# First norm of a transformer step: rows scaled inside the turning product, and constant products ahead of it

**Trace summary.** One profiled execution on the slowest core, in us unless ns is written; L12 is line 12 of the kernel. 1 busy time (PEld: TensorE's weight loads), 2 busy tenths in 40 slices (PEclk: granted clock), 3 DMA queues, 4 the chain that ended last, 5 costly groups with the idle time before them and its releaser, 6 DMA issues.

```text
span 950.2 us, 17215 instructions
## 1 busy us (share of the span) xinstructions
PE 897.2 (94%) x7051; PEld 855.9 (90%) x7051; DVE 577.5 (61%) x1115; ACT 421.0 (44%) x751; POOL 273.9 (29%) x161
## 2 busy tenths in 40 slices
PE   3999999999889999999999968899999999999997
PEld 3889999989888889888999958899999999999997
DVE  5582656557784445565545667785259884278842
ACT  5552443534453544445444445563235662155432
POOL 2442313222323223232333102225322225222351
PEclk9999999999998999999999979999999999999999
DMA  8323122121421221212114427774357774277522
GB/s 239 89 72 85 57 77 68 56 73 50 110 67 52 61 68 46 67 46 68 46 35 141 109 64 164 165 164 123 111 107 172 175 169 133 58 166 156 138 72 64
DMA packets 154293, 94.59 MB, mean 100 GB/s; under 512 B 4064, under 2 KB 145078, under 8 KB 154214
## 3 DMA queue, kind: packets, MB, share of 16 engines
q1 hardware_dynamic: 138246, 71.88, 26.9%
q0 software_dynamic: 9504, 17.31, 10.6%
q10 hardware_dynamic: 6464, 4.29, 1.7%
HBM read 71.87 MB, written 3.60 MB: 79 GB/s over the span
## 4 chain that ended last, share of the span: by engine, by line
PE 68%; DVE 15%; ACT 6%; DMA 6%; issue 3%; ACTq 1%; SPq 0%; POOL 0%; DVEq 0%; POOLq 0%
PE G L583 13%; PE G L585 12%; PE G L584 12%; PE X L845 3%; PE X L847 3%; PE X L848 3%; PE G L845 3%; PE G L847 3%; PE G L848 3%; DMA wraw<-in_w_up_dram 3%; PE X L752 2%; DVE qAT L1542 2%; DMA csum<-csum 2%; PE X L736 2%; PE X L723 1%
## 5 line engine op out<-in xcount | busy, mean ns | idle before, releaser
L583 PE MATMUL G<-h_hi,w_hi 128*128 128x272 f32 x1296 | 389.2, 300 | 6.7 <-DVE rv L1505 2.8
L585 PE MATMUL G<-h_hi,w_lo 128*128 128x272 f32 x1296 | 375.9, 290 | 0.0
L584 PE MATMUL G<-h_lo,w_hi 128*128 128x272 f32 x1296 | 374.6, 289 | 0.0
L532 POOL TENSOR_TENSOR w_lo<-wraw,w_hi 128x1024 fp32r<-128x1024 f32 x85 | 215.7, 2541 | 423.9 <-ACT w_hi L946 423.9
L583 PEld LDWEIGHTS G<-h_hi,w_hi 128*128 128x128 f32 x1296 | 245.3, 189 | 18.4 <-issue 13.8
L584 PEld LDWEIGHTS G<-h_lo,w_hi 128*128 128x128 f32 x1296 | 245.7, 190 | 0.6
L585 PEld LDWEIGHTS G<-h_hi,w_lo 128*128 128x128 f32 x1296 | 245.2, 189 | 0.0
L946 ACT ACTIVATE w_hi<-wraw 128x1024 fp32r<-128x1024 f32 x129 | 135.1, 1050 | 64.3 <-PE G L585 38.6
L1840 DVE TENSOR_TENSOR rs<-G,rv 128x544 f32<-128x544 f32 x24 | 17.4, 724 | 79.5 <-PE G L585 79.5
L1146 ACT ACTIVATE prob<-prob,nm 128x256 f32<-128x256 f32 (+2 forms) x80 | 36.7, 460 | 63.0 <-DVE sd L1574 63.0
L540 POOL DMA_DIRECT2D wraw<-csum x22 | 18.8, 857 | 158.6 <-DVE csum L1721 102.0
(11 more groups left out here) (299 smaller groups left out, 1826.4 us busy)
## 6 DMA issues: line engine op xcount, KB each, us to landing
wraw<-in_w_in_dram SPq DMA_DIRECT2D x53, 512.0 KB
wraw<-in_w_gate_dram SPq DMA_DIRECT2D x22, 512.0 KB
wraw<-in_w_up_dram SPq DMA_DIRECT2D x22, 512.0 KB
csum<-csum POOLq DMA_DIRECT2D x44, 256.0 KB, 6.2
wraw<-in_w_down_dram SPq DMA_DIRECT2D x16, 512.0 KB
wraw<-csum POOLq DMA_DIRECT2D x22, 256.0 KB, 3.5
wraw<-in_w_out_dram SPq DMA_DIRECT2D x8, 512.0 KB
wraw<-in_w_down_dram SPq DMA_DIRECT2D x8, 384.0 KB
```

The costliest lines, as they stand in the source:

```text
L532: pool.tensor_tensor(w_lo[:, slot, :, :], wraw[:, slot, :, :], w_hi[:, slot, :, :].bitcast(F32), ALU.subtract).then_inc(w_split, 1)
L583: pe.matmul(o, w_hi[:, slot, kc, :], b_hi[:, kc, cols], start=(kc == 0), stop=False)
L584: pe.matmul(o, w_hi[:, slot, kc, :], b_lo[:, kc, cols], start=False, stop=False)
L585: mm = pe.matmul(o, w_lo[:, slot, kc, :], b_hi[:, kc, cols], start=False, stop=(kc == last))
```

**Old kernel.**

- median of 3 runs: 950.14 us
- profiled execution, its own time: 951.9 us
- span of its profile: 950.2 us
- TensorE busy: 897.2 us (94%)
- TensorE weight loads busy (beside its products): 855.9 us (90%)
- VectorE busy: 577.5 us (61%)
- ScalarE busy: 421.0 us (44%)
- GpSimd busy: 273.9 us (29%)
- DMA moved: 94.59 MB, mean 100 GB/s

**Reference program.**

```python
def _rmsnorm(x, g):
    xf = x.astype(jnp.float32)
    y = xf * lax.rsqrt(jnp.mean(xf * xf, axis=-1, keepdims=True) + EPS)
    return (y * g.astype(jnp.float32)).astype(x.dtype)

h = _rmsnorm(x, g_mix[l])
qa, ka, va, qb, kb, vb, rb, a1, ga, gb = jnp.split(h @ w_in, SPLIT_POINTS, axis=-1)
...                                   # windowed attention and gated linear attention
x = _merge(x, oa, ob, rb, ga, gb, g_ob[l], w_out[l])
x = _ffn(x, g_ffn[l], w_gate[l], w_up[l], w_down[l])
```

**Patch.** The rows are no longer scaled. VectorE writes, for each block of tokens, a 128x128 (32x32) diagonal matrix with the roots, and TensorE multiplies the raw rows by it in a true float32 product in place of the transpose, so that one product turns and scales. The diagonals lie in the memory of `att`, which is written later. TensorE also gets 34 products of a constant matrix of ones with itself, whose result nobody reads: 24 once the second block of rows has landed and 10 once the fourth has, all ahead of the two small products that turn the parameters and spread the sinks. The turn of the parameters out of PSUM now stands behind the diagonals on VectorE.

```diff
--- before.py
+++ after.py
@@ -63,7 +63,6 @@
 SJ = NJ - 1
 
 ROWS_ACT, ROWS_DVE = (0, 2, 4), (1, 3)
-SCALE_ACT, SCALE_DVE = (0, 2), (1, 3, 4)
 
 
 
@@ -241,6 +240,7 @@
         vB = tensor(gla, "vB", [P, 2, NJ, DV])
         Ssmp = tensor(gla, "Ssmp", [P, 2, DV])
         Sfin = tensor(gla, "Sfin", [P, 2, DV])
+        root_diag = att
         gla.close()
 
 
@@ -342,8 +342,7 @@
         x_sq = sem("x_sq")
         x_sums = sem("x_sums")
         x_root = sem("x_root")
-        x_scaled_act = sem("x_scaled_act")
-        x_scaled_dve = sem("x_scaled_dve")
+        diag_ok = sem("diag_ok")
         x_turned = sem("x_turned")
         h_hi_ok = sem("h_hi_ok")
         h_ok = sem("h_ok")
@@ -586,8 +585,17 @@
                 return mm
 
 
+            def keep_busy(count):
+
+                for _ in range(count):
+                    pe.matmul(G[0][:, 640:640 + P], ones[:, :], ones[:, :], start=True, stop=True)
+
             pe.wait_ge(const_pool, 1)
             pe.wait_ge(const_dve, 1)
+            pe.wait_ge(in_x[1], 16)
+            keep_busy(24)
+            pe.wait_ge(in_x[3], 16)
+            keep_busy(10)
             pe.wait_ge(in_small, 16 * N_SMALL)
             pe.transpose(G[0][:, 0:24], prow[:, :], ident[0:24, 0:24])
             pe.matmul(G[0][:, 512:512 + HEADS_A], ones[0:1, :], srow[:, :], start=True, stop=True)\
@@ -596,14 +604,13 @@
 
 
             def turn_input(c):
-                if c % (KC // 2) == 0:
-                    pe.wait_ge(x_scaled_act, len(SCALE_ACT) * (1 + c // (KC // 2)))
-                    pe.wait_ge(x_scaled_dve, len(SCALE_DVE) * (1 + c // (KC // 2)))
                 if c >= 3:
                     pe.wait_ge(h_ok, c - 2)
                 for j, (t0, nt) in enumerate(TOK):
-                    mm = pe.transpose(TURNED[c % 3][:, t0:t0 + nt], xtok[0:nt, j, c * P:(c + 1) * P],
-                                      ident[0:nt, 0:nt])
+                    if c == 0:
+                        pe.wait_ge(diag_ok, j + 1)
+                    mm = pe.matmul(TURNED[c % 3][:, t0:t0 + nt], xtok[0:nt, j, c * P:(c + 1) * P],
+                                   root_diag[0:nt, j, 0:nt], start=True, stop=True)
                 mm.then_inc(x_turned, 1)
 
             for c in range(3):
@@ -1000,12 +1007,6 @@
             link(act.activation(rs[:, 0:NJ], rv[:, 0:NJ], ACT.Ln, scale=1.0 / D, bias=eps[:, :]))
             act.activation(rt[:, 0:NJ], rs[:, 0:NJ], ACT.Exp, scale=-0.5).then_inc(r_ok, 1)
             high_part(0)
-            act.wait_ge(x_root, 1)
-            for part in range(2):
-                for j in SCALE_ACT:
-                    x = xtok[0:TOK[j][1], j, part * D // 2:(part + 1) * D // 2]
-                    act.activation(x, x, ACT.Copy, scale=rt[0:TOK[j][1], j:j + 1])\
-                        .then_inc(x_scaled_act, 1)
             act.wait_ge(param_ok, 1)
             for c in range(KC):
                 if c in (3, 6):
@@ -1369,14 +1370,13 @@
             dve.wait_ge(r_ok, 1)
             link(dve.tensor_scalar(rv[:, 0:NJ], rv[:, 0:NJ], 1.0 / D, EPS, ALU.mult, ALU.add))
             refine(rv[:, 0:NJ], rt[:, 0:NJ], rs[:, 0:NJ], x_root)
+            dve.wait_ge(x_root, 1)
+            dve.wait_ge(const_pool, 1)
+            for j, (t0, nt) in enumerate(TOK):
+                dve.tensor_scalar(root_diag[0:nt, j, 0:nt], ident[0:nt, 0:nt], rt[0:nt, j:j + 1], None, ALU.mult)\
+                    .then_inc(diag_ok, 1)
             dve.wait_ge(setup_pe, 1)
             dve.tensor_copy(param[:, :], G[0][:, 0:24]).then_inc(param_ok, 1)
-            dve.wait_ge(x_root, 1)
-            for part in range(2):
-                for j in SCALE_DVE:
-                    x = xtok[0:TOK[j][1], j, part * D // 2:(part + 1) * D // 2]
-                    dve.tensor_scalar(x, x, rt[0:TOK[j][1], j:j + 1], None, ALU.mult).then_inc(x_scaled_dve, 1)
-
             dve.wait_ge(param_ok, 1)
             link(dve.tensor_scalar(param[:, G_Q:G_Q + 1], param[:, G_Q:G_Q + 1], HD ** -0.5, None, ALU.mult))
             link(dve.tensor_scalar(param[:, G_OB:G_OB + 2], param[:, G_OB:G_OB + 2], 0.25, None, ALU.mult))
```

**Forecast.** TensorE was taken as the bound, almost never idle once rows arrive. Turns from 17.7 us plus 16.2 us end the first tile at 33.9 against 31.2; about 2.5 us more gives 952.5 us, range 949.5 to 956.0.

**After the run.** The edit cost 0.62% of the run time.

| | before | after |
|---|---|---|
| median | 949.78 us (5 runs, 947.75 to 954.76) | 956.61 us (5 runs, 954.45 to 958.01) |
| ratio, 95% interval | | 1.0062 [1.0032, 1.0093] |
| profiled execution, its span | 951.9 us, 950.2 us | 955.5 us, 953.8 us |

The kernel is slower by 0.6%: 5.9 us by the ratio (3.0 to 8.8), 6.8 by the medians. It stays within 1%, and the forecast shift was 2.4 us. The median lies 0.6 us above the top of the range; the ratio gives 955.7 us, just inside it.

The account below looks back on a forecast made before the run.

Parts of the forecast that it names:

- later start of the turns: First turns on TensorE, held by the constants and two set-up products (0.5 us): start at 17.7 us, 2.2 us later than before.
- dearer turns: Five turns of a chunk as true products at full pace: 1.25 us with gaps, against 0.61 us before as transposes.
- what the full pace gives: From the turns' start all runs at full pace, where before TensorE ran at half until about 24.6 us; dearer turns take it.
- The step that failed: After the first normalised rows TensorE is almost never idle, so a shift of its start reaches the end nearly whole.
- The pace doubled: TensorE warm-up during the constants, begun at 6.05 us: half pace rises to full after 5 to 6 us.
- the 34 products: Constants on TensorE before the turns: 11 slow (5.5 us) and 23 fast (5.7 us), ending near 17.2 us.
- From there to the end of the first tile: Turns and tile products after the turns' start: 3.7 + 10.2 + 2.3 = 16.2 us, first tile ending at 33.9.
- The diagonals: Five small VectorE products replacing the scaling: 0.2 us each, so the turns could start at about 13 us.

**Why the prediction was only half right.**

The prediction was a loss of about 2.4 us (952.5, range 949.5 to 956.0), by a later start of the turns and by dearer turns (true float32 products in place of transposes) that eat what the full pace gives. The direction was right and the change stayed within 1%; the size was not: 5.9 us by the ratio (3.0 to 8.8), with a median of 956.61, just above the range. That the ratio gives 955.7 us, inside it, is luck: nothing in the range was meant for a loss after the first weight tile.

**The main cause.** The loss has two parts. 1.8 us stand at the end of the first weight tile: its successor starts at 32.96 us against 31.15. It is the dearer turns, less what the full pace gives back. The other part is about 4 us by the times. In the profiled executions what there is of it comes after 530 us, in the feed-forward part. It goes with the added TensorE instructions, even where they delay nothing: with 34 tiny products in TensorE's idle time, ended by 9.5 us and without delay to the first tile, the kernel before took 3.1 us more (0.9 to 5.3). Pure delays of 2.3 and 6.2 us, without a TensorE instruction, cost 1.8 and 6.2 us and nothing further.

By what path added instructions cost time so much later is open. Three things are shown beside it. The 16 KB blocks of the instruction queue are fetched at other times against the rest. In the profiled execution of the kernel after, one accumulating transfer near 700 us took 5.12 us against 3.27 before, TensorE waited 3.1 us instead of 1.4, and the granted clock was 0.66 in the 5 us around, where it had been 1.00; with tiny products in place of the constants the same step came (4.49 us, 0.70), with tiny products in the kernel before it did not. And the granted clock over the whole span was 0.985 or 0.986 in all five executions of the kernel after, against a mean of 0.989 before, which is worth an estimated 3.6 us; in the kernel before with true products for its turns, which also lost 3.8 us after the first tile, it was not lower. That one of these brings the other is not shown. The Trainium skill, page "Runtime: NRT & Kernel Launch", section "Instruction fetch mechanics", says that engines refill their instruction memory in 16 KiB blocks over a DMA queue and that crossing such a block is mostly hidden. The size of the packets here agrees (0.92 MB in 56); whether crossing a block costs anything, no run here shows by itself.

**The step that failed** is the one that summed only to the first tile, on the grounds that TensorE is almost never idle afterwards so that a shift reaches the end as it is. A shift does: the pure delays show it. But the change was more than a shift, and the sum had no term for what 108 more TensorE records do after the first tile, which came to about 4 us. The clearest witness is the kernel before with the full-width constants alone: its first tile ended 2.5 us earlier, and it was 1.7 us slower (0.1 to 3.3).

**The start of the turns** was forecast at 17.7 us and came at 16.10. The pace doubled 4.0 us after the first constant, not after 5 to 6, and the 34 products took 9.8 us, not 11.2. This term was 1.6 us too high. From there to the end of the first tile it took 16.9 us and not 16.2, so that the end came at 32.96 us, 0.9 earlier than forecast.

**The dearer turns** were sized well: 1.25 us a chunk forecast, 1.32 measured, against 0.6 to 0.7 as transposes. They are the main loss at the first tile: with the turns issued as products with the identity and nothing else changed it ended 5.4 us late, three chunks of them at half pace. The constants pay part of it back, 2.5 us when they stand alone; with both in place, and without the scaling, 1.8 us of loss are left.

**The diagonals** were priced at 0.2 us each, ready by 13 us. That is right only if VectorE starts them all before GpSimd starts on the low part of the first weight tile. In the kernel after the roots were ready only at 13.10, against 11.90 before, as the last rows landed later (their sum began at 10.57 against 9.38). The diagonals began at 13.13, GpSimd at 13.32, the second diagonal took 2.42 us, and all five were done at 16.29. The constants hid it, as TensorE was busy until 15.7. With tiny products in their place all turns but the first began only at 15.23, and the first tile was 4.8 us late. So the constants are worth more here than their pace alone: they cover a wait that was there in two of the four profiled kernels with diagonals and not in the other two. The Trainium skill, page "SBUF — State Buffer", section "Who interferes with whom", says that `tensor_scalar` in a two-port mode and a GpSimd instruction exclude each other, and that whichever starts first holds the ports for its whole length. By that rule the trace agrees: the second diagonal started at 13.34, just behind GpSimd, and took 2.42 us against 0.27 for the same operation without GpSimd beside it, and the block ends with GpSimd's low part (15.76 and 15.68 us). Which mode the diagonals ran in, the trace does not show.

**What to carry to other kernels.**

Sum a change to the point where its engine becomes continuously busy, and then ask separately what else it moves: two kernels whose first tile ended within 0.1 us of each other differed by 3.1 us in the end, with no other difference than 34 small products executed in idle time. Warm-up work for TensorE must be judged against its own price and its own length: 34 products of 128 columns doubled the pace after 4.0 us and brought the first tile forward by 2.5 us, but the time did not come down. Before moving small VectorE operations to a new place, look at what GpSimd does at that moment; a short one can stand for GpSimd's whole instruction.

**What the runs showed that was not expected.**

- A float32 product with 128x128 weights and only 8 columns took 0.43 us at half pace (14.64 us for 34); with 32 columns of weights 0.11 us (3.77 for 34). Narrowing the moving side of such a filler saved nothing; narrowing the weights did.
- TensorE ran 14.6 us of 8-column products back to back and stayed at half pace, and for some 11 us after them; with 128-column products the pace doubled after 4.0 us.
- Instructions that held nothing up where they stand cost 3.1 us (0.9 to 5.3) in a program of 950 us.
- The same five diagonals took 1.01 us where VectorE's first one began 0.8 to 0.9 us ahead of GpSimd's low part, and 3.14 to 3.16 us where it began 0.2 us ahead.
